# Hybrid encoder step on 8 cores: fewer identity products at the start, an earlier second half of the heads, and another order of the last norm

**Trace summary.** How to read it: one execution, slowest core, us unless ns; L and a number is a source line. 1 busy time by engine, 2 the same in 40 slices (tenths; PEclk the granted TensorE clock), 3 DMA queues, 4 the chain that set the end, 5 groups by cost and what they waited for, 6 DMA issues and landing times.

```text
span 407.2 us, 5943 instructions; the slowest of 8 cores (405.3 to 407.2 us)
## 1 busy us (share of the span) xinstructions
PE 394.5 (97%) x2195; PEld 320.5 (79%) x2195; DVE 269.0 (66%) x411; ACT 254.2 (62%) x394; POOL 43.9 (11%) x70
## 2 busy tenths in 40 slices
PE   7999999999999999999999999999999999999991
PEld 7877568888566989889898766757779979899980
DVE  3636978526468677766566867496878776765482
ACT  4678775423866777575467754595756776656461
POOL 2530050000122011010101000001000110101200
PEclk9999999999999999999999999999999999999996
DMA  7999999910389999999999999999999999999301
GB/s 222 281 333 336 334 321 301 299 63 0 103 238 293 278 342 333 340 330 324 317 338 340 328 315 312 313 328 311 244 337 326 315 327 330 330 335 330 108 9 56
DMA packets 31607, 112.18 MB, mean 276 GB/s; under 512 B 3880, under 2 KB 3912, under 8 KB 31568
## 3 DMA queue, kind: packets, MB, share of 16 engines
q1 hardware_dynamic: 29808, 107.23, 81.4%
q0 software_dynamic: 1472, 4.18, 4.1%
q10 hardware_dynamic: 288, 0.29, 0.2%
HBM read 109.80 MB, written 1.89 MB: 274 GB/s over the span
## 4 chain that ended last, share of the span: by engine, by line
PE 81%; DVE 9%; ACT 5%; issue 3%; POOL 1%; DVEq 0%; POOLq 0%; ACTq 0%
PE banks L846 19%; PE banks L773 8%; PE banks L775 8%; PE banks L774 8%; PE banks L786 6%; PE banks L881 5%; PE banks L880 5%; PE banks L879 5%; DVE wlo L639 5%; PE banks L792 2%; PE banks L1260 2%; ACT whi L1298 2%; PE banks L1218 1%; PE banks L984 1%; PE banks L1049 1%
## 5 line engine op out<-in xcount | busy, mean ns | idle before, releaser
L639 DVE TENSOR_TENSOR wlo<-wraw,whi 128x1024 fp32r<-128x1024 f32 x127 | 154.7, 1245 | 62.1 <-ACT whi L1298 60.9
L1298 ACT ACTIVATE whi<-wraw 128x1024 fp32r<-128x1024 f32 x127 | 130.6, 1052 | 33.0 <-PE banks L1051 11.5
L846 PE MATMUL banks<-xf,wraw 128*128 128x128 f32 x704 | 82.2, 275 | 0.0
L846 PEld LDWEIGHTS banks<-xf,wraw 128*128 128x128 f32 x704 | 80.9, 192 | 0.7
L773 PE MATMUL banks<-whi,xh 128*128 128x512 f32 (+1 forms) x160 | 64.8, 405 | 0.6 <-DVE xh L1731 0.5
L775 PE MATMUL banks<-whi,xh 128*128 128x512 f32 (+1 forms) x160 | 61.3, 383 | 0.0
L774 PE MATMUL banks<-wlo,xh 128*128 128x512 f32 (+1 forms) x160 | 61.3, 383 | 0.0
L786 PE MATMUL banks<-wraw,xf 128*128 128x512 f32 x96 | 44.7, 598 | 0.3 <-issue 0.2
L773 PEld LDWEIGHTS banks<-whi,xh 128*128 128x128 f32 x160 | 30.1, 188 | 9.5 <-issue 3.5
L774 PEld LDWEIGHTS banks<-wlo,xh 128*128 128x128 f32 x160 | 30.2, 189 | 6.8 <-issue 1.3
L879 PE MATMUL banks<-whi,hb 128*128 128x512 f32 x88 | 35.4, 403 | 0.0
(11 more groups left out here) (286 smaller groups left out, 515.0 us busy)
## 6 DMA issues: line engine op xcount, KB each, us to landing
wraw<-in_a SPq DMA_DIRECT2D x44, 512.0 KB, 12.4
wraw<-in_v SPq DMA_DIRECT2D x44, 512.0 KB, 13.3
wraw<-in_d SPq DMA_DIRECT2D x32, 512.0 KB, 11.7
wraw<-in_e SPq DMA_DIRECT2D x12, 512.0 KB, 13.3
wraw<-in_wo SPq DMA_DIRECT2D x8, 512.0 KB, 18.8
wraw<-in_wv SPq DMA_DIRECT2D x8, 512.0 KB, 18.7
wraw<-in_out SPq DMA_DIRECT2D x8, 512.0 KB, 15.0
wraw<-in_ka SPq DMA_DIRECT2D x8, 512.0 KB, 12.3
```

Source lines behind the costliest of these rows:

```text
L639: ve.tensor_tensor(wlo[:, s, :], wraw[:, b % NRAW, :], fb(whi[:, s, :]), ALU.subtract).then_inc(w_split, 1)
L846: ins = mm(out["v"][:, cut(i, P)], wraw[:, b % NRAW, cut(k, P)], xf[:, k, :], start=(k == 0), stop=(k == KT - 1))
L1298: a(whi[:, s % NSP, :], wraw[:, c % NRAW, :], ACT.Copy).then_inc(w_high, 1)
```

**Starting point.**

- time, median of 3 runs: 409.11 us (408.96 to 409.51)
- profiled execution: its own time, and its span: 408.92 us, 407.2 us (slowest core; the cores lie between 405.3 and 407.2)
- granted TensorE clock, mean of the cores: 0.992 to 0.995
- TensorE busy (PE): 394.5 us, 97%
- VectorE (DVE), ScalarE (ACT), GpSimd (POOL) busy: 269.0, 254.2, 43.9 us
- chain that ended last: PE 81%, DVE 9%, ACT 5%, issue 3%
- HBM read: 109.8 MB, 274 GB/s with the writes over the span

**Computes.**

```python
def rmsnorm(x, g):
    y = x * lax.rsqrt(jnp.mean(x * x, axis=-1, keepdims=True) + 1e-6)
    return y * g

# layer 0
proj = rmsnorm(x, g_norm) @ w_in              # q, k, v, o and the gates
h, c, n, m = mlstm_scan(q, k, v, li, lf, ...)
h = h * lax.rsqrt(jnp.mean(h * h, axis=-1, keepdims=True) + NORM_EPS)   # per head
x = x + (h.reshape(B, T, D) * g_out * sigmoid(o)) @ w_out
x = x + conv_ffn(x, ...)
# layer 1: stick-breaking attention and conv_ffn
x = x + attention(x, ...) @ w_sb_o
x = x + conv_ffn(x, ...)
y = rmsnorm(x, g_final)
```

**Patch.** Four edits. The identity is multiplied 13 times and not 24 (26 instructions and not 48). On ScalarE and VectorE the rounding, scaling and rest of the heads' second half (`hT` 1) stand ahead of the next weight splits, where they stood behind them. The last norm handles the second half of the row as two parts of 256 columns; the mean of the first three quarters, with epsilon, is worked out while the last quarter is still being squared, and enters the logarithm as its bias, with the last quarter's sum as its input scaled by 1/D. The Newton step takes two instructions after the exponential, not three, since its factor of -0.5 has moved into the product with the gain.

```diff
-WARM = 24
+WARM = 13
+
+Y_PARTS = (slice(0, 512), slice(512, 768), slice(768, 1024))
@@ ScalarE, after the scan
                 high(USE[r, "hT", 0], 1, 0)
                 act.preload_act_table_set(LN_EXP)
+                high(USE[r, "hT", 1], 1, 1)
                 prep(b0 + 23)
                 prep(b0 + 24)
                 if r == 0:
...
                         freed(a(num[:, i, :, :], bank(u)[:, 0:2 * VW].rearrange("p (e c) -> p e c", e=2), ACT.Copy), u)
-                high(USE[r, "hT", 1], 1, 1)
@@ ScalarE, finish
-                for c in range(2):
-                    act.wait_ge(y_added, 2 * n + c + 1)
-                    sum_squares(x[:, cut(c)], fin[:, c:c + 1], y_squared)
+                for k, part in enumerate(Y_PARTS):
+                    act.wait_ge(y_added, 3 * n + k + 1)
+                    sum_squares(x[:, part], fin[:, k:k + 1], y_squared)
+                act.wait_ge(y_squared, 3 * (n + 1))
                 act.wait_ge(y_mean, n + 1)
-                own.link(a(fin[:, 3:4], fin[:, 2:3], ACT.Ln))
+                own.link(a(fin[:, 3:4], fin[:, 2:3], ACT.Ln, scale=1.0 / D, bias=fin[:, 6:7]))
                 a(fin[:, 3:4], fin[:, 3:4], ACT.Exp, scale=-0.5).then_inc(y_raw, 1)
@@ VectorE, after the scan
                 h_low(0)
+                h_scaled(1)
+                h_low(1)
                 prep(b0 + 23)
                 prep(b0 + 24)
-                h_scaled(1)
-                h_low(1)
@@ VectorE, finish
-                for c in range(2):
-                    u = USE[r, "y", c]
-                    dve.wait_ge(y_made, 2 * n + c + 1)
-                    v.scalar_tensor_tensor(out=x[:, cut(c)], in0=bank(u), scalar=rstd, in1=x[:, cut(c)], op0=ALU.mult,
-                                           op1=ALU.add).then_inc(y_added, 1)
-                    dve.wait_ge(y_added, 2 * n + c + 1)
-                    dve.sem_inc(out_free[WHERE[u][0]], 1)
-                    v.tensor_tensor(y2[:, cut(c)], x[:, cut(c)], gfin[:, cut(c)], ALU.mult).then_inc(y_gained, 1)
-                dve.wait_ge(y_squared, 2 * (n + 1))
-                own.link(v.tensor_tensor(fin[:, 2:3], fin[:, 0:1], fin[:, 1:2], ALU.add))
-                v.tensor_scalar(fin[:, 2:3], fin[:, 2:3], 1.0 / D, EPS, ALU.mult, ALU.add).then_inc(y_mean, 1)
+                first, second, third = Y_PARTS
+
+                def added(u, part):
+                    at = part.start % HALF
+                    v.scalar_tensor_tensor(out=x[:, part], in0=bank(u)[:, at:at + part.stop - part.start], scalar=rstd,
+                                           in1=x[:, part], op0=ALU.mult, op1=ALU.add).then_inc(y_added, 1)
+
+                def gained(part):
+                    v.scalar_tensor_tensor(out=y2[:, part], in0=x[:, part], scalar=-0.5, in1=gfin[:, part], op0=ALU.mult,
+                                           op1=ALU.mult).then_inc(y_gained, 1)
+
...
+                added(u, first)
...
+                gained(first)
+                dve.wait_ge(y_squared, 3 * n + 1)
+                own.link(v.tensor_scalar(fin[:, 5:6], fin[:, 0:1], 1.0 / D, EPS, ALU.mult, ALU.add))
+                u = USE[r, "y", 1]
+                dve.wait_ge(y_made, 2 * n + 2)
+                added(u, second)
+                added(u, third)
...
+                gained(second)
+                dve.wait_ge(y_squared, 3 * n + 2)
+                v.tensor_scalar(fin[:, 6:7], fin[:, 1:2], 1.0 / D, fin[:, 5:6], ALU.mult, ALU.add).then_inc(y_mean, 1)
+                gained(third)
+                dve.wait_ge(y_squared, 3 * n + 3)
+                dve.wait_ge(y_mean, n + 1)
+                own.link(v.tensor_scalar(fin[:, 7:8], fin[:, 2:3], 1.0 / D, fin[:, 6:7], ALU.mult, ALU.add))
                 dve.wait_ge(y_raw, n + 1)
-                newton(fin).then_inc(y_root, 1)
+                own.link(v.tensor_scalar(fin[:, 4:5], fin[:, 3:4], fin[:, 3:4], fin[:, 7:8], ALU.mult, ALU.mult))
+                v.tensor_scalar(fin[:, 5:6], fin[:, 4:5], -3.0, fin[:, 3:4], ALU.add, ALU.mult).then_inc(y_root, 1)
```

More of the change, by code:

```diff
@@ L1686, in finish @@
             def finish(r, n):
-                for c in range(2):
-                    act.wait_ge(y_added, 2 * n + c + 1)
-                    sum_squares(x[:, cut(c)], fin[:, c:c + 1], y_squared)
+                for k, part in enumerate(Y_PARTS):
+                    act.wait_ge(y_added, 3 * n + k + 1)
+                    sum_squares(x[:, part], fin[:, k:k + 1], y_squared)
+                act.wait_ge(y_squared, 3 * (n + 1))
                 act.wait_ge(y_mean, n + 1)
-                own.link(a(fin[:, 3:4], fin[:, 2:3], ACT.Ln))
+                own.link(a(fin[:, 3:4], fin[:, 2:3], ACT.Ln, scale=1.0 / D, bias=fin[:, 6:7]))
                 a(fin[:, 3:4], fin[:, 3:4], ACT.Exp, scale=-0.5).then_inc(y_raw, 1)
                 act.wait_ge(y_root, n + 1)
-                act.wait_ge(y_gained, 2 * n + 1)
+                act.wait_ge(y_gained, 3 * n + 1)
                 a(y2[:, cut(0)], y2[:, cut(0)], ACT.Copy, scale=fin[:, 5:6]).then_inc(y_first, 1)
@@ new lines, in gained @@
+                def gained(part):
+                    v.scalar_tensor_tensor(out=y2[:, part], in0=x[:, part], scalar=-0.5, in1=gfin[:, part], op0=ALU.mult,
+                                           op1=ALU.mult).then_inc(y_gained, 1)
+                u = USE[r, "y", 0]
+                dve.wait_ge(y_made, 2 * n + 1)
+                added(u, first)
+                dve.wait_ge(y_added, 3 * n + 1)
+                dve.sem_inc(out_free[WHERE[u][0]], 1)
+                gained(first)
+                dve.wait_ge(y_squared, 3 * n + 1)
@@ new lines, in finish @@
+                own.link(v.tensor_scalar(fin[:, 5:6], fin[:, 0:1], 1.0 / D, EPS, ALU.mult, ALU.add))
[3 more added lines that the diff above has]
+                added(u, third)
+                dve.wait_ge(y_added, 3 * n + 3)
+                dve.sem_inc(out_free[WHERE[u][0]], 1)
+                gained(second)
+                dve.wait_ge(y_squared, 3 * n + 2)
+                v.tensor_scalar(fin[:, 6:7], fin[:, 1:2], 1.0 / D, fin[:, 5:6], ALU.mult, ALU.add).then_inc(y_mean, 1)
@@ L2296, in finish @@
                 dve.wait_ge(y_root, n + 1)
-                dve.wait_ge(y_gained, 2 * (n + 1))
+                dve.wait_ge(y_gained, 3 * (n + 1))
                 v.tensor_scalar(y2[:, cut(1)], y2[:, cut(1)], fin[:, 5:6], None, ALU.mult).then_inc(y_second, 1)
```

**Effect.** Change in run time: +0.28%.

| | before | changed |
|---|---|---|
| time, median | 409.3 us (12 runs, 408.71 to 409.82) | 410.41 us (7 comparable runs, 409.81 to 411.25) |
| ratio | | 1.0028, 95% interval 1.0019 to 1.0037 |
| profiled execution, time and slowest span | 408.92, 407.2 us | 410.08, 408.3 us |
| TensorE busy | 394.5 us | 393.3 us |

The kernel became slower by about 1.1 us; 406.2 us was forecast.

A forecast was written before the change was run, and what follows sets the result against it. The prediction took TensorE to bound the kernel, busy for 394.5 of 407.2 us. Terms of 2.0 (start), 0.5 (heads) and 0.35 us (end) sum to 2.85: 409.1 - 2.9 = 406.2 us, range 405.3 to 407.8.

The forecast's parts named there:

- The start: TensorE's start: first real product near 7.8 instead of 10.3 us, less 0.4 and about 0.1 given back; term 2.0 us.
- the slow clock: At TensorE's start: identity instructions take about 0.21 us each until about 8 us, half that later; about 0.1 us given back.
- The clock: Behind the identity products: gap delays TensorE's rate doubling, some 6 us at half rate, costing 3 us; 409.9 us; slower 0.04.
- The heads: Heads' second half: TensorE's waits of about 0.2 us for `xf` and 0.52 for `xh` both go; term 0.5 us.
- The last norm: At the end: two mean steps of about 0.16 us and one Newton step go, one 0.19 read added; term 0.35 us.

**Why the prediction was wrong.**

The forecast was 406.2 us with a range of 405.3 to 407.8; measured were 410.41 us, 0.28% (0.19 to 0.37%) slower than before. The main cause is the start. Fewer identity products let TensorE begin its real work sooner, but what it needs next comes by DMA and is not ready sooner, so it idles; on some of the eight cores its clock then falls from 2.4 to 1.2 GHz for about 3.5 us, and the time is that of the slowest core. The start was to give 2.0 us; with the cut in identity products alone the kernel took 409.63 us against 409.09, about 0.5 us more. That is some 2.5 of the 4.0 us between forecast and measurement. The moved heads were to give 0.5 us and cost about 0.5, by the traces.

- **The start, reckoned at 2.0 us of gain: the step that failed.** The forecast let the first real product start 2.5 us sooner and gave back only 0.4 us at the second weight block and 0.1 to the slow clock. It took the readiness of the second weight block (13.85 us) from one core of one execution, and then counted the head start less a small wait as gain. In the trace of the changed kernel that block is ready between 13.98 and 16.27 us, depending on the core and on when the third input tile lands; in the trace of before it was 13.71 to 15.40. Before, TensorE came to the block at 14.55 to 15.94 us: on the core that was read 2.1 us after it was ready, but on the seven others only 0.05 to 1.0 us after, so there most of a head start had to end as waiting. On core 6 a head start of 2.27 us shrank to 0.20 at the second block.
- **The clock, named in the forecast as the way to a slower kernel and given too little weight.** It was looked for only in the gap right behind the identity products, as a delayed rise (some 6 us at half rate, a cost of 3 us), and with 4% for a slower kernel. On core 6 it came after a 1.90 us wait at the second block: the granted clock reads 0.50 in the window from 18 to 20 us, and the first product for the gates, which follow that block, came 1.50 us late, though the block had begun 0.20 us early. Four of eight cores fell, after 1.89 to 2.29 us of idleness (three at the second block, one right behind the identity products), and ended at 408.0 to 408.3 us; the four that did not fall ended at 405.0 to 406.1. That idleness does it is shown by two kernels that both let the first real product wait for the second input tile: with 13 identity products, and TensorE idle ahead of that product, 411.95 us and seven of eight cores fallen; with 28, which fill that stretch, 410.27 us and none fallen. The Trainium skill (TensorE: Matmul & The Clock Gate, What's actually happening) says that "the default state is throttled, and activity releases the throttle". The trace agrees for the rise: core 6 worked without a pause from 15.74 us on and its clock was back at 1.00 in the window from 21 us. But the fall at about 17.2 us lay within that work, 1.5 us after the pause had ended.
- **The metric.** With the cut in identity products alone, the median core's span went from 406.6 to 405.95 us, but the median of the slowest core from 407.35 to 407.75, and the ratio was 1.0012 (1.0001 to 1.0024). The forecast reasoned from one core.
- **The heads, reckoned at 0.5 us of gain: wrong in sign.** The two waits, for `xf` and for `xh`, did go as forecast. The forecast also said that the splits (VectorE's work on the next weight blocks) would move into GpSimd's state updates, but set no price on it. Two splits took 3.61 us in place of 2.35, and TensorE waited 1.39 us for the addition to `x`; from the transpose of the heads' second half to that of `x` it took 9.27 to 9.29 us and not 8.82 to 8.85, and to the last product of the run 286.74 to 286.84 and not 286.24 to 286.34, on every core: about 0.5 us lost for good. With GpSimd's two sums left out and 24 identity products, the same order took 8.04 us to the transpose of `x`, and the kernel ran in 408.02 us, ratio 0.9982 (0.9968 to 0.9996). The Trainium skill (SBUF — State Buffer, SBUF: two separate sides) describes a port pair shared by VectorE and GpSimd as an exclusive lock, which counts for VectorE operations with two SBUF inputs too, against GpSimd operations that read SBUF. The trace agrees: the splits read two SBUF tiles, lengthened only beside GpSimd's sums, and ended in turn with them, at 118.72, 119.80, 120.86 and 121.94 us, 1.06 to 1.08 us apart.
- **The last norm, reckoned at 0.35 us: oversized, since one cost was left out.** The chain behind the last squares shrank from 1.57 to 1.23 us, but halving the last 512 columns made the squares end about 0.2 us later behind the last product. Net 0.15 us (3.51 to 3.36).
- **How much each part carries.** The cut in identity products alone made 0.12% of the 0.28%, by its timing. For the heads and the norm together, with 24 identity products, there are only two runs to compare, 408.6 and 409.97 us, against 409.09 of before; their +0.5 and -0.15 us are read from traces. The three add up to about 0.85 of the 1.1 us (0.5 + 0.5 - 0.15). The remainder lies within the intervals; where it comes from is not shown.

**To carry to other kernels.**

Work that only fills an engine has a use if the wait it covers would let the clock fall: cut it no further than the slowest of the following inputs, read on every core and, where several executions are at hand, in each. (No count between 13 and 24 was timed here, so where the best one lies is open.) A head start counts only up to the next thing that comes by DMA. Before moving VectorE work, look at what GpSimd does in the stretch where it lands, and price the overlap by a row where the two already meet; here one such row of before (1.72 us for an operation that takes 0.68 elsewhere) had the price.

**What had not been expected of the hardware.**

- In the changed kernel and in the one with only the identity products cut, idle stretches of 1.89 to 2.33 us in TensorE were followed by a half clock in all six cores that had one; stretches up to 1.72 us were not. In the kernel with 13 products and the first real product made to wait for the second input tile, one core passed through 3.27 us unharmed. A fall cost about 1.6 us: on core 6 of the changed kernel the 24 products of the second block took 6.99 us from the first start to the last, and 5.3 to 5.4 without it. In the kernel with the forced wait it cost 1.6 to 2.7 us (12.74 to 13.83 us from the first real product to the first for the gates, and 11.17 on the core that did not fall).
- The fall can come late: on core 6 of the changed kernel TensorE had been at work again since 15.74 us when the clock fell at about 17.2. It can also come while the engine is idle: with the forced wait, core 7 ran no product from 10 to 11 us, and its granted clock read 0.50 there.
- VectorE's and GpSimd's additions and subtractions on tiles in SBUF took turns: two splits and two sums that met ended 1.06 to 1.08 us apart, so that a split took 1.47 and 2.22 us (1.23 alone) and a sum 2.07 (1.19 alone).
- When the same tile is ready differs by about 2 us from core to core: the rest of the second block ended at 13.98 us on core 5 and at 16.27 on core 2 in one execution of the changed kernel.
